# Tokens stored by residue within blocks of 128, and two groups of values computed with stationary weights

## The chip, the cores and the metric

The kernel runs on the eight cores of one Trainium2 chip. Core c computes output tokens 128c to 128c+127 and exchanges nothing with the others. The time is device time of the slowest core, in microseconds (us). TensorE (PE) multiplies, ScalarE (ACT), VectorE (DVE) and GpSimd (POOL) do elementwise work, SyncE (SP) issues the DMAs.

## The reference

One layer over 1024 tokens of 1024 features; all data is float32.

```python
h = rmsnorm(x, norm_mix_g)
a_u, a_v, b_b, b_c, b_x, c_q, c_k, c_v, d_z, gates = split(h @ w_in)
y_a = gmlp_spatial_gate(a_u, a_v, ...) @ w_a_out        # causal 128 x 128 mixing within a chunk
y_b = (b_b * causal_short_conv(b_c * b_x, b_conv)) @ w_b_out
y_c = dilated_mixture(c_q, c_k, c_v, rel_bias) @ w_c_out
y_d = multiscale_pool(d_z, d_w, d_scale) @ w_d_out
g = sigmoid(gates).reshape(B, S, 4, D_MODEL)
x = x + (g[0]*y_a + g[1]*y_b + g[2]*y_c + g[3]*y_d) @ w_o
x = x + square(relu(rmsnorm(x, norm_ff_g) @ w_ff1)) @ w_ff2
return rmsnorm(x, final_g)
```

`dilated_mixture` has three groups of four heads of 64: (window, step) = (128, 1), (512, 4), (2048, 16). In group 1 query t sees keys t, t-4, ... of its own residue mod 4; in group 2 keys t-16, t-32 and so on, back to the start.

## The kernel before

Each core gets the last 1024 tokens up to its own 128 (`WIN`), features on partitions, in natural order (`x_raw`). ScalarE and DVE split the scaled features into a high and a low part, `feat[:, 0]` and `feat[:, 1]`, and each product is three fp32r matmuls: high x high, weights low x high, weights high x low. Weights come as 142 units of 512 KB (the first two in eight pieces) through 8 raw slots; ScalarE copies a unit to `w_hi` (L1347), DVE (first 640 columns, L898) and POOL (last 384, L377) subtract to get `w_lo`, in 5 slots. A slot is refilled when TensorE's mark in `FREED_BY` is reached. SP issues raw unit u when the low parts of unit u-8 are done. The order of all work is written out by hand (`MARKS`), the engines meet through semaphores, and each engine keeps to its order.

In order: the head computes group 2's values "V2" (L502 to L508; eight steps of k), features as stationary operand, weights moving, during the loading of x. Token tiles are `row_tile(i)`: for group 2, residue r and half h of the window, 128 tokens four apart; for group 1, 128 tokens of a residue among the last 640. Then the sums of squares (L515), the row factors (DVE L967 to L984: gathers from PSUM, a diagonal written in the order of tokens, L980 and L984, and a broadcast by matmul, L580), group 2's queries, group 1's keys (`keys1`), and group 2's keys taken back through the weights (`taken_back`, QK_k), whose scores S2_k read the features at every fourth token (L626 to L628). With the last of them go six matmuls for the bias by distance (L613). DVE scales it to `dist_sb`, SP writes it to `dist_scratch` in DRAM (L335: 4 heads x 32 rows x 416, three times), issues five weight units, waits for those writes, reads the bias back in 16 DMAs (L344, L348) and goes on with the weights at unit 26, which belongs to group 0's keys (K0). On TensorE the first two gates (G0_0, G0_1: gates 0), group 1's values "V1" (units 16 and 17, both held until its end), the next two (gates 1) and K0 follow; then queries, the far part of the attention, and per head scores (L689 to L693), minimum (L1098), exponent (L1461) and transposes, among the near units D, Bc, Bx (144 tokens: own and 16 before, scaled at L1117). Then the branches, the merge, the projection and the feed-forward part.

Group 2's q is stored by residue (r, i); a few copies (`perm`, `natural`) go between the two orders.

## Time and profile before

| | |
|---|---|
| median of 3 runs | 388.73 us (388.09 to 394.63) |
| span of the profiled execution (slowest core, core 3) | 389.5 us |
| spans of all cores | 384.3 to 389.5 us |
| TensorE busy | 351.9 us (90%) |
| DVE busy | 292.7 us (75%) |
| POOL busy | 226.5 us (58%) |
| ScalarE busy | 207.9 us (53%) |
| read from DRAM | 82.14 MB, 214 GB/s over the span |

A busy TensorE counts an issued matmul up to its modelled end, so two neighbours overlap; the pace of a stream is the distance between two starts. The engines' rows, the DMA's landing times and the stretches below are all of core 3.

### The profile page before, as it was taken

What the parts mean: (1) busy time and instruction counts of PE and PEld (TensorE: products, weight loads), DVE (VectorE), ACT (ScalarE), POOL (GpSimd) and SP (SyncE); (2) the same over time, 40 slices, a digit from 0 to 9 for tenths busy, and PEclk for the clock granted to TensorE, in tenths of its full rate; (3) what the DMA queues carried; (4) which work ended last, traced back from release to release, by engine and by line L of the source; (5) the groups of instructions that cost most, each with busy time, mean ns of one, the idle gap of its engine ahead of it and who ended that gap; (6) DMA issues with size and microseconds to landing.
All of it is one profiled execution on the core that took longest, in us unless ns stands there. A gap on an engine that the chain in (4) does not pass through costs nothing.

```text
span 389.5 us, 5563 instructions; the slowest of 8 cores (384.3 to 389.5 us)
## 1 busy us (share of the span) xinstructions
PE 351.9 (90%) x1918; PEld 301.1 (77%) x1918; DVE 292.7 (75%) x386; ACT 207.9 (53%) x277; POOL 226.5 (58%) x167
## 2 busy tenths in 40 slices
PE   1999998999999999888998968878799999998992
PEld 1999998999789998867787946556588877766882
DVE  1896049521863039799789989999878988999996
ACT  3991037211290066673663547655477875687571
POOL 0004024100384039694866457599789999999894
PEclk9999999999899999999998999999699999999998
DMA  6999303410345689778997533787989999899901
GB/s 188 308 297 291 118 20 98 157 54 2 114 105 133 137 225 313 259 254 257 250 329 252 166 117 131 260 296 237 300 272 317 303 336 314 299 318 320 358 34 55
DMA packets 26658, 83.66 MB, mean 215 GB/s; under 512 B 3431, under 2 KB 6759, under 8 KB 26632
## 3 DMA queue, kind: packets, MB, share of 16 engines
q1 hardware_dynamic: 26632, 83.31, 67.0%
q8 instruction: 16, 0.26, 0.3%
q14 instruction: 10, 0.08, 0.1%
HBM read 82.14 MB, written 1.16 MB: 214 GB/s over the span
## 4 chain that ended last, share of the span: by engine, by line
PE 49%; DVE 38%; issue 5%; ACT 5%; DMA 1%; SPq 0%; ACTq 0%; DVEq 0%
DVE w_lo L898 24%; PE banks L485 8%; PE banks L486 8%; PE banks L487 8%; PE banks L502 4%; PE banks L505 4%; PE banks L508 4%; ACT w_hi L1347 3%; PE banks L626 2%; PE banks L628 2%; PE banks L627 2%; DMA w_raw<-in_w 1%; PE banks L731 1%; DVE bias L1066 1%; DVE late L1215 1%
## 5 line engine op out<-in xcount | busy, mean ns | idle before, releaser
L377 POOL TENSOR_TENSOR w_lo<-w_raw,w_hi 128x384 fp32r<-128x384 f32 x140 | 207.5, 1511 | 128.9 <-ACT w_hi L1347 128.8
L898 DVE TENSOR_TENSOR w_lo<-w_raw,w_hi 128x640 fp32r<-128x640 f32 x140 | 181.8, 1335 | 60.5 <-ACT w_hi L1347 58.8
L1347 ACT ACTIVATE w_hi<-w_raw 128x1024 fp32r<-128x1024 f32 x140 | 140.9, 1052 | 55.9 <-PE banks L487 26.0
L485 PE MATMUL banks<-w_hi,features 128*128 128x512 f32 (+1 forms) x336 | 125.5, 374 | 10.5 <-DVE w_lo L898 8.4
L487 PE MATMUL banks<-w_hi,features 128*128 128x512 f32 (+1 forms) x336 | 120.3, 358 | 0.0
L486 PE MATMUL banks<-w_lo,features 128*128 128x512 f32 (+1 forms) x336 | 120.2, 358 | 0.0
L485 PEld LDWEIGHTS banks<-w_hi,features 128*128 128x128 f32 x336 | 68.7, 204 | 31.8 <-issue 16.3
L487 PEld LDWEIGHTS banks<-w_hi,features 128*128 128x128 f32 x336 | 68.8, 205 | 8.1
L486 PEld LDWEIGHTS banks<-w_lo,features 128*128 128x128 f32 x336 | 68.8, 205 | 5.5 <-issue 0.2
L502 PE MATMUL banks<-w_hi,features 128*128 128x256 f32 x64 | 17.8, 402 | 7.9 <-DVE w_hi L943 7.9
L502 PEld LDWEIGHTS banks<-w_hi,features 128*128 128x128 f32 x64 | 16.5, 330 | 7.9 <-DVE w_hi L943 7.9
L1015 DVE TENSOR_TENSOR qk<-banks,qk 128x512 fp32r<-128x512 f32 x8 | 5.5, 692 | 17.8 <-ACT qk L1429 17.8
L505 PE MATMUL banks<-w_lo,features 128*128 128x256 f32 x64 | 17.6, 400 | 0.0
L1390 ACT ACTIVATE v<-banks,rs_columns 128x256 f32<-128x256 f32 x7 | 3.0, 472 | 27.2 <-PE banks L487 27.2
L505 PEld LDWEIGHTS banks<-w_lo,features 128*128 128x128 f32 x64 | 16.5, 331 | 0.0
L508 PE MATMUL banks<-w_hi,features 128*128 128x256 f32 x64 | 16.2, 400 | 0.0
L1556 ACT ACTIVATE tail<-tail 128x512 f32<-128x512 f32 x8 | 5.1, 632 | 20.4 <-DVE tail L1299 20.4
L1429 ACT ACTIVATE qk<-banks 128x512 fp32r<-128x512 f32 x8 | 4.8, 595 | 20.7 <-PE banks L594 20.7
L508 PEld LDWEIGHTS banks<-w_hi,features 128*128 128x128 f32 x64 | 15.7, 330 | 0.0
L478 PE MATMUL banks<-features,w_hi 128*128 128x320 f32 (+1 forms) x48 | 14.6, 304 | 0.2 <-POOL w_lo L377 0.2
L480 PE MATMUL banks<-features,w_hi 128*128 128x320 f32 (+1 forms) x48 | 14.4, 300 | 0.0
L479 PE MATMUL banks<-features,w_lo 128*128 128x320 f32 (+1 forms) x48 | 14.4, 300 | 0.0
(227 smaller groups left out, 440.4 us busy)
## 6 DMA issues: line engine op xcount, KB each, us to landing
w_raw<-in_w SPq DMA_DIRECT2D x140, 512.0 KB, 5.8
x_raw<-in_xT SPq DMA_DIRECT2D x7, 512.0 KB, 9.7
w_raw<-in_w SPq DMA_DIRECT2D x8, 128.0 KB, 8.3
dist_scratch<-dist_sb SPq DMA_DIRECT2D x3, 208.0 KB
x_raw<-in_xT SPq DMA_DIRECT2D x2, 256.0 KB, 4.3
bias<-dist_scratch SPq DMA_DIRECT2D x4, 128.0 KB, 3.9
bias<-dist_scratch SPq DMA_DIRECT2D x8, 64.0 KB, 4.4
tail<-in_x_own SPq DMA_DIRECT2D x1, 512.0 KB, 8.3
```

The costliest lines, as they stand in the source:

```text
L377: pool.tensor_tensor(w_lo[:, s, c], w_raw[:, raw, c], w_hi[:, s, c].bitcast(F32), ALU.subtract).then_inc(w_lo_pool, 1)
L478: pe.matmul(dst, w_hi[:, s, c], feat[:, 0, k, toks], start=k == 0, stop=False)
L479: pe.matmul(dst, w_lo[:, s, c], feat[:, 0, k, toks], start=False, stop=False)
L480: return pe.matmul(dst, w_hi[:, s, c], feat[:, 1, k, toks], start=False, stop=k == KT - 1)
L485: pe.matmul(dst, act(0), w_hi[:, s, c], start=first, stop=False)
L486: pe.matmul(dst, act(0), w_lo[:, s, c], start=False, stop=False)
L487: return pe.matmul(dst, act(1), w_hi[:, s, c], start=False, stop=last)
L502: pe.matmul(dst, feat[:, 0, k, toks], w_hi[:, s, c], start=k == 0 and h == 0, stop=False)
L505: pe.matmul(dst, feat[:, 0, k, toks], w_lo[:, s, c], start=False, stop=False)
L508: mm = pe.matmul(dst, feat[:, 1, k, toks], w_hi[:, s, c], start=False, stop=k == KT - 1 and i >= 4)
L898: dve.tensor_tensor(w_lo[:, s, c], w_raw[:, raw, c], w_hi[:, s, c].bitcast(F32), ALU.subtract).then_inc(w_lo_dve, 1)
L1347: act.activation(w_hi[:, s, :], w_raw[:, raw, :], ACT.Copy).then_inc(w_hi_done, 1)
```

## The change

The window's tokens are stored, within each block of 128, as 4 residues of 32 steps: position 32r + i of a block holds token 4i + r of it. The output rows come back in this order and are put right on the host, as the inputs are. The features get 16 more columns, a copy of the 16 tokens before the own block (`halo_set`), so that the near units read one run of 144.

Group 2's values are computed turned (`v2T`): weights stationary, two blocks of 128 channels, moving 512 packed tokens; then copied by ScalarE by residue and half, and turned by 16 transposes (V2T_0 to V2T_3), with the row factor applied in the second copy. Group 1's values likewise: 5 blocks in two cuts of 384 and 256 tokens, scaled by DVE into `v1T` in an order by residue, 10 transposes (V1T_0 to V1T_2). Unit 16 is now free after the first block of channels. Group 2's scores read the features by `residue(...)`: eight runs of 32. The four gathers for group 1 are gone. Where natural order matters (near scalings, group 0's keys, pool means, convolution, probabilities, spatial mask) elementwise operations permute: the near scalings are two each, kT0 is two, the mask is four operations on 32 partitions, the minimum of the scores is left in PSUM and ScalarE's exponent writes the permuted ring.

```diff
+BLOCKS = WIN // P
+RES, STEP = 4, P // 4
+COLS = WIN + HALO
...
-MARKS += [*gate_parts(0, 0), *gate_parts(0, 1), "V1_0", "V1_1", "V1", *gate_parts(1, 0), *gate_parts(1, 1),
+MARKS += [*gate_parts(0, 0), "V2T_0", "V2T_1", *gate_parts(0, 1), "V2T_2", "V2T_3", "V1.0", "V1", *gate_parts(1, 0),
+          "V1T_0", "V1T_1", "V1T_2", *gate_parts(1, 1),
...
-    if _m in ("V2", "V1", "V0", f"QK_{KT - 1}"):
+    if _m in ("V2", "V0", f"QK_{KT - 1}"):
         UNITS += [("K2" if _m[0] == "Q" else _m, _i, _m) for _i in range(2)]
-    elif _work in ("K1", "K0", "Q_0", "Q_1", "Q_2", "A", "D", "Bc", "Bx", "Bb") or _m[0] in "GYEF" or _m[:2] == "wo":
+    elif _work in ("K1", "V1", "K0", "Q_0", "Q_1", "Q_2", "A", "D", "Bc", "Bx", "Bb") or _m[0] in "GYEF" or _m[:2] == "wo":
...
+        def residue(ap, r, first=0, last=BLOCKS):
+
+            return ap[:, first * P:last * P].rearrange("p (g r i) -> p r g i", r=RES, i=STEP)[:, r]
+
+        def rows_of(ap, i):
+
+            if i < R_V2:
+                return ap[:, OWN - P + i * P:OWN + i * P]
+            r, h = divmod(i - R_V2, 2)
+            return residue(ap, r, h * BLOCKS // 2, (h + 1) * BLOCKS // 2)
...
-            pool.affine_select(out=ws_sb, in_=ws_sb, compare_op=ALU.is_ge, fill=0.0, base=0,
-                               pattern=[[0, 4], [1, P]], channel_multiplier=-1).then_inc(ws_masked, 1)
+            for r in range(RES):
+                rows = slice(STEP * r, STEP * r + STEP)
+                held = ws_sb[rows].rearrange("p g (r i) -> p g r i", r=RES)
+                pool.wait_ge(*((conv_ready, 1) if r == 0 else (ws_masked, r)))
+                pool.affine_select(out=held, in_=held, compare_op=ALU.is_ge, fill=0.0, base=-r,
+                                   pattern=[[0, 4], [1, RES], [RES, STEP]], channel_multiplier=-RES).then_inc(ws_masked, 1)
+            pool.wait_ge(ws_masked, RES)
...
-            read_by[0:4] = [(v_set, r + 1) for r in range(4)]
+            read_by[0:4] = [(v2T_set, i + 1) for i in range(4)]
             for k in range(KT):
                 pe.wait_ge(head_hi, k + 1)
-                s, c = k // 4, slice(k % 4 * WIDTH, (k % 4 + 1) * WIDTH)
-                spots = [(bank(r)[:, h * WIDTH:(h + 1) * WIDTH], row_tile(R_V2 + 2 * r + h)) for h in range(2) for r in range(4)]
+                s, c = k // 4, lambda blk: slice(k % 4 * WIDTH + blk * P, k % 4 * WIDTH + (blk + 1) * P)
+                toks = lambda h: slice(h * HALF, (h + 1) * HALF)
                 for h in range(2):
                     if h == 0 and k == 0:
                         pe.wait_ge(h_first, 1)
                     else:
                         pe.wait_ge(h_hi, k + 1)
-                    for dst, toks in spots[4 * h:4 * h + 4]:
-                        pe.matmul(dst, feat[:, 0, k, toks], w_hi[:, s, c], start=k == 0 and h == 0, stop=False)
-                    pe.wait_ge(head_lo, k + 1)
-                    for dst, toks in spots[4 * h:4 * h + 4]:
-                        pe.matmul(dst, feat[:, 0, k, toks], w_lo[:, s, c], start=False, stop=False)
+                    for blk in range(2):
+                        pe.matmul(bank(2 * blk + h), w_hi[:, s, c(blk)], feat[:, 0, k, toks(h)], start=k == 0, stop=False)
+                pe.wait_ge(head_lo, k + 1)
+                for h in range(2):
+                    for blk in range(2):
+                        pe.matmul(bank(2 * blk + h), w_lo[:, s, c(blk)], feat[:, 0, k, toks(h)], start=False, stop=False)
                 pe.wait_ge(h_lo, k + 1)
-                for i, (dst, toks) in enumerate(spots):
-                    mm = pe.matmul(dst, feat[:, 1, k, toks], w_hi[:, s, c], start=False, stop=k == KT - 1 and i >= 4)
+                for h in range(2):
+                    for blk in range(2):
+                        mm = pe.matmul(bank(2 * blk + h), w_hi[:, s, c(blk)], feat[:, 1, k, toks(h)], start=False, stop=k == KT - 1)
...
-                    toks = slice(r, WIN, 4)
-                    pe.matmul(dst, qk[:, k % 2, 0, r, :], feat[:, 0, k, toks], start=k == 0, stop=False)
-                    pe.matmul(dst, qk[:, k % 2, 0, r, :], feat[:, 1, k, toks], start=False, stop=False)
-                    mm = pe.matmul(dst, qk[:, k % 2, 1, r, :], feat[:, 0, k, toks], start=False, stop=k == KT - 1)
+                    toks = lambda part_: residue(feat[:, part_, k, :], r)
+                    pe.matmul(dst, qk[:, k % 2, 0, r, :], toks(0), start=k == 0, stop=False)
+                    pe.matmul(dst, qk[:, k % 2, 0, r, :], toks(1), start=False, stop=False)
+                    mm = pe.matmul(dst, qk[:, k % 2, 1, r, :], toks(0), start=False, stop=k == KT - 1)
...
+            def values_turned(name, count, src, tiles):
+                dst = take(name, v_set, count)
+                for j, tile in enumerate(tiles):
+                    for blk in range(2):
+                        at = j * WIDTH + blk * P
+                        mm = pe.transpose(dst[:, at:at + P], src[:, blk, tile * P:(tile + 1) * P], ident[:])
+                done(mm, name)
+
+            def values1(blk, name):
+                u = U["V1", blk]
+                weights(u)
+                for i in range(2):
+                    dst = take(f"V1_{blk}{i}", v1T_set, 2 * blk + i + 1)
+                    toks = slice(V1_CUTS[i], V1_CUTS[i + 1])
+                    for k in range(KT):
+                        mm = by_weights(dst[:, 0:toks.stop - toks.start], u, tile_cols(k), toks, k)
+                done(mm, name)
+
             gate(0, 0)
-
+            pe.wait_ge(v2T_set, 4)
+            values_turned("V2T_0", 1, v2T, (0, 1))
+            values_turned("V2T_1", 2, v2T, (2, 3))
             gate(0, 1)
-
-            tiles1 = [row_tile(R_V1 + r) for r in range(4)]
-            values("V1", "V1_0", tiles1[0:2], 5)
-            values("V1", "V1_1", tiles1[2:4], 6)
-            values("V1", "V1", [own], 7)
+            values_turned("V2T_2", 3, v2T, (4, 5))
+            values_turned("V2T_3", 4, v2T, (6, 7))
+            for blk, name in enumerate(parts("V1", 2)):
+                values1(blk, name)
 
             gate(1, 0)
+            pe.wait_ge(v1T_set, 4)
+            values_turned("V1T_0", 5, v1T, (0, 1))
+            values_turned("V1T_1", 6, v1T, (2, 3))
+            values_turned("V1T_2", 7, v1T, (4,))
...
-            for i in range(R_V1, R_ALL):
-                ins = gather(i, rs_b[:], rsc)
-            ins.then_inc(rsc_set, 1)
...
+            def scaled_values1(blk):
+
+                for g in range(K1_TOKENS // P - 1):
+                    i, at = (0, g * P) if g < 3 else (1, 0)
+                    by_key = lambda ap: ap.rearrange("p (r a b) -> p r b a", r=RES, b=RES)
+                    t = slice(WIN - K1_TOKENS + g * P, WIN - K1_TOKENS + (g + 1) * P)
+                    dst = v1T[:, blk, 0:K1_TOKENS - P].rearrange("p (r b g a) -> p g r b a", r=RES, b=RES, g=4)[:, g]
+                    ins = dve.tensor_tensor(dst, by_key(bank(BANK[f"V1_{blk}{i}"])[:, at:at + P]), by_key(rs_b[:, t]), ALU.mult)
+                    if g == 2:
+                        ins.then_inc(v1T_set, 1)
+                dve.tensor_tensor(v1T[:, blk, K1_TOKENS - P:], bank(BANK[f"V1_{blk}1"])[:, P:2 * P], rs_b[:, own], ALU.mult).then_inc(v1T_set, 1)
+
+            for blk, mark in enumerate(parts("V1", 2)):
+                reached(dve, mark)
+                scaled_values1(blk)
+                refill(mark)
+            refill(*gate_parts(1, 0))
...
-            dve.tensor_tensor(kT0[:], bank(BANK["K0"]).rearrange("p (a b) -> p a b", a=2),
-                              rs_b[:, WIN - K0_TOKENS:].unsqueeze(1).to_broadcast([P, 2, K0_TOKENS]), ALU.mult).then_inc(kT_set, 1)
+            by_block = lambda ap: ap.rearrange("p (g r i) -> p g r i", g=2, r=RES)
+            for blk in range(2):
+                ins = dve.tensor_tensor(kT0[:, blk, :].rearrange("p (g i r) -> p g r i", g=2, r=RES), by_block(bank(BANK["K0"])[:, blk * K0_TOKENS:(blk + 1) * K0_TOKENS]),
+                                        by_block(rs_b[:, WIN - K0_TOKENS:]), ALU.mult)
+            ins.then_inc(kT_set, 1)
...
-                if h >= 2:
-                    reached(dve, f"PT_{h - 2}")
-                dve.tensor_tensor_reduce(out=p_ring[h % 2], in0=bank(BANK[f"S_{h}"]), in1=bias[:, h, :], scale=-DH ** -0.5,
+                dve.tensor_tensor_reduce(out=bank(BANK[f"S_{h}"]), in0=bank(BANK[f"S_{h}"]), in1=bias[:, h, :], scale=-DH ** -0.5,
...
-                return dve.tensor_tensor(dst, dst, rs_b[:, toks].unsqueeze(1).to_broadcast([P, 2, n]), ALU.mult)
+                apart = lambda ap: ap.rearrange("p a (r i) -> p a r i", r=RES)
+                dve.tensor_tensor(dst[:, :, 0:HALO].rearrange("p a (i r) -> p a r i", r=RES), apart(near_raw[:, :, P:NEAR]),
+                                  rs_b[:, OWN - P:OWN].rearrange("p (r i) -> p r i", r=RES)[:, :, STEP - HALO // RES:].unsqueeze(1).to_broadcast([P, 2, RES, HALO // RES]), ALU.mult)
+                return dve.tensor_tensor(dst[:, :, HALO:NEAR].rearrange("p a (i r) -> p a r i", r=RES), apart(near_raw[:, :, 0:P]),
+                                         rs_b[:, own].rearrange("p (r i) -> p r i", r=RES).unsqueeze(1).to_broadcast([P, 2, RES, STEP]), ALU.mult)
...
+            act.wait_ge(h_lo, KT)
+            tails = feat[:, :, :, OWN - P:OWN].rearrange("p a k (r i) -> p (a k) r i", r=RES)[:, :, :, STEP - HALO // RES:]
+            act.activation(feat[:, :, :, WIN:COLS].rearrange("p a k (r i) -> p (a k) r i", r=RES), tails.bitcast(F32), ACT.Copy).then_inc(halo_set, 1)
...
-            for r in range(4):
+            for blk in range(2):
                 for h in range(2):
-                    i = 2 * r + h
-                    ins = act.activation(v2[:, i, :], bank(r)[:, h * WIDTH:(h + 1) * WIDTH], ACT.Copy, scale=rsc[:, R_V2 + i:R_V2 + i + 1])
-                ins.then_inc(v_set, 1)
+                    act.activation(v2T[:, blk, :].rearrange("p (r h g i) -> p h r g i", r=RES, h=2, i=STEP)[:, h],
+                                   bank(2 * blk + h).rearrange("p (g r i) -> p r g i", r=RES, i=STEP), ACT.Copy).then_inc(v2T_set, 1)
...
+            values("V2T_0", v2[:, 0:2, :], (R_V2, R_V2 + 1))
+            values("V2T_1", v2[:, 2:4, :], (R_V2 + 2, R_V2 + 3))
             gate(0, 1)
-            act.wait_ge(rsc_set, 3)
-            values("V1_0", v1[:, 0:2, :], (R_V1, R_V1 + 1))
-            values("V1_1", v1[:, 2:4, :], (R_V1 + 2, R_V1 + 3))
-            values("V1", v1[:, 4:5, :], (R_OWN,))
-            refill("V1")
+            values("V2T_2", v2[:, 4:6, :], (R_V2 + 4, R_V2 + 5))
+            values("V2T_3", v2[:, 6:8, :], (R_V2 + 6, R_V2 + 7))
+            refill(*parts("V1", 2))
 
             gate(1, 0)
+            values("V1T_0", v1[:, 0:2, :], (None, None))
+            values("V1T_1", v1[:, 2:4, :], (None, None))
+            values("V1T_2", v1[:, 4:5, :], (None,))
...
-                act.activation(p_ring[h % 2], p_ring[h % 2], ACT.Exp, scale=-1.0, bias=amax[:, h:h + 1], accum_out=den[:, h:h + 1]).then_inc(p_ready, 1)
+                if h >= 2:
+                    reached(act, f"PT_{h - 2}")
+                held = p_ring[h % 2].rearrange("p (c r i) -> p c i r", i=STEP, r=RES)
+                act.activation(held, bank(BANK[f"S_{h}"]).rearrange("p (c i r) -> p c i r", i=STEP, r=RES), ACT.Exp, scale=-1.0, bias=amax[:, h:h + 1], accum_out=den[:, h:h + 1]).then_inc(p_ready, 1)
...
+        window = window.reshape(BLOCKS, P, D)[:, stored].reshape(WIN, D)
```

How rows moved, from the instruction lists. On TensorE in the head, before: the last step of k (`w_hi` and `w_lo` move, `features` stand) and the sums.

```order
L502 MATMUL banks<-w_hi,features 128x256 x4
L505 MATMUL banks<-w_lo,features 128x256 x4
L502 MATMUL banks<-w_hi,features 128x256 x4
L505 MATMUL banks<-w_lo,features 128x256 x4
L508 MATMUL banks<-w_hi,features 128x256 x8
L515 MATMUL banks<-sqacc,ones 128x512 x2
```

The same place of TensorE after the change.

```order
L521 MATMUL banks<-features,w_hi 128x512 x4
L525 MATMUL banks<-features,w_lo 128x512 x4
L529 MATMUL banks<-features,w_hi 128x512 x4
L536 MATMUL banks<-sqacc,ones 128x512 x2
L504 MATMUL banks<-w_hi,features 128x256
```

The step's 24 matmuls of 256 columns have become 12 of 512, with the operands' places changed. On DVE from the last scores of group 2 to the bias, before (`dist_sb` is the distance table, `p` the far scores).

```order
L898 TENSOR_TENSOR w_lo<-w_raw,w_hi 128x640 x2
L967 ISA squares,rs_columns<-rs_b,ident 128x128
L967 ISA rs_columns 128x1
...
L1032 TENSOR_SCALAR dist_sb<-banks 4x416 x3
L1037 TENSOR_TENSOR p<-banks,rs_b 128x256 x4
L898 TENSOR_TENSOR w_lo<-w_raw,w_hi 128x640 x18
L1044 TENSOR_TENSOR bias<-bias,pen_b 128x256
```

The same place of DVE after the change.

```order
L943 TENSOR_TENSOR w_lo<-w_raw,w_hi 128x640 x2
L1073 TENSOR_SCALAR dist_sb<-banks 4x416 x3
L1078 TENSOR_TENSOR p<-banks,rs_b 128x256 x4
L943 TENSOR_TENSOR w_lo<-w_raw,w_hi 128x640 x8
L1089 TENSOR_TENSOR v1T<-banks,rs_b 128x16x8 x4
L1092 TENSOR_TENSOR v1T<-banks,rs_b 128x128
L943 TENSOR_TENSOR w_lo<-w_raw,w_hi 128x640
L1089 TENSOR_TENSOR v1T<-banks,rs_b 128x16x8 x4
L1092 TENSOR_TENSOR v1T<-banks,rs_b 128x128
L943 TENSOR_TENSOR w_lo<-w_raw,w_hi 128x640 x9
L1103 TENSOR_TENSOR bias<-bias,pen_b 128x256
```

The gathers ahead of the distances are gone, and the 18 low parts ahead of the bias stand around two sets of scaled values.

## Rows read from the trace of the kernel before

**Rows 1.** Busy time in stretches of core 3 (x: instructions; PEclk: granted clock).
```profile
core 3: us, PE busy (x) PEld busy (x) DVE busy (x) ACT busy (x) POOL busy (x), PEclk, DMA share, GB/s
7.80:52.90 45.10, 45.03 (x193) 45.03 (x194) 25.73 (x28) 21.26 (x26) 4.91 (x3) 1.00 0.75 231
...
103.50:105.90 2.40, 2.40 (x7) 1.91 (x7) 2.40 (x6) 0.00 (x0) 0.00 (x0) 0.52 0.61 226
...
115.40:140.66 25.26, 25.26 (x122) 25.26 (x121) 4.64 (x3) 3.62 (x7) 5.50 (x4) 1.00 0.60 141
140.66:160.80 20.14, 19.91 (x124) 17.70 (x123) 17.36 (x19) 13.60 (x21) 15.70 (x10) 1.00 0.98 308
...
180.00:280.00 100.00, 84.87 (x535) 66.03 (x534) 92.99 (x134) 57.20 (x79) 71.27 (x61) 0.95 0.73 235
```

**Rows 2.** Timeline of TensorE: start, duration, line, operation, count.
```profile
47.26 1.09 PE L502 MATMUL banks<-w_hi,features 128*128 128x256 f32 x4
...
52.86 1.88 PE L515 MATMUL banks<-sqacc,ones 128*128 128x512 f32 x4
...
54.93 0.28 PE L485 MATMUL banks<-w_hi,features 128*128 128x256 f32 x1
55.05 0.28 PE L486 MATMUL banks<-w_lo,features 128*128 128x256 f32 x1
...
65.66 1.20 PE L580 MATMUL banks<-diag,ones_r 128*128 128x512 f32 x4 [1.01 <-DVE diag L984]
...
96.70 0.42 PE L627 MATMUL banks<-features,qk 128*128 128x256 f32 x1
96.93 0.42 PE L628 MATMUL banks<-features,qk 128*128 128x256 f32 x1
...
140.90 0.40 PE L486 MATMUL banks<-w_lo,features 128*128 128x512 f32 x1
141.13 0.39 PE L487 MATMUL banks<-w_hi,features 128*128 128x512 f32 x1
...
173.34 1.04 PE L671 MATMUL banks<-ident,p 128*128 128x128 f32 x8
```

**Rows 3.** Timeline of DVE around the head, and after unit 30's low part.
```profile
27.25 1.29 DVE L949 SCALAR_TENSOR_TENSOR features<-x_raw,cols_sb,features 128x1024 fp32r<-128x1024 f32 x1
28.44 3.19 DVE L935 TENSOR_TENSOR sqacc<-sqacc,squares 128x1024 f32<-128x1024 f32 x2
31.55 3.91 DVE L898 TENSOR_TENSOR w_lo<-w_raw,w_hi 128x640 fp32r<-128x640 f32 x3
...
61.94 3.66 DVE L984 SCALAR_TENSOR_TENSOR diag<-ident,rs_columns,diag 128x128 fp32r<-128x128 f32 x8
...
157.11 1.24 DVE L1044 TENSOR_TENSOR bias<-bias,pen_b 128x256 f32<-128x256 f32 x1
```

**Rows 4.** Groups of instructions by line (busy us, mean ns, idle before them).
```profile
L377 POOL TENSOR_TENSOR w_lo<-w_raw,w_hi 128x384 fp32r<-128x384 f32 x140 | 207.5, 1511 | 128.9 <-ACT w_hi L1347 128.8
...
L1347 ACT ACTIVATE w_hi<-w_raw 128x1024 fp32r<-128x1024 f32 x140 | 140.9, 1052 | 55.9 <-PE banks L487 26.0 <-PE banks L508 22.2 <-DMA w_raw<-in_w 3.3
...
L1037 DVE TENSOR_TENSOR p<-banks,rs_b 128x256 f32<-128x256 f32 x4 | 2.1, 588 | 0.0
...
L1117 DVE TENSOR_TENSOR late<-late,rs_b 128x288 f32<-128x288 f32 x3 | 1.3, 446 | 0.0
```

**Rows 5.** Timeline of SP's DMA issues.
```profile
104.11 3.55 SPq L335 DMA_DIRECT2D dist_scratch<-dist_sb  x3
...
130.39 7.08 SPq L344 DMA_DIRECT2D bias<-dist_scratch  x12
...
139.49 0.83 SPq L312 DMA_DIRECT2D w_raw<-in_w  x2
```

**Rows 6.** Landing time of weight issues: at 109.1 us, then at 139.5 us.
```profile
DMA to landing us min/median/max: 23.1/23.1/23.1
...
DMA to landing us min/median/max: 5.2/5.2/5.2
```

129 lines of the change are left out of this document (62 added, 67 removed), and 2 rows, old and new, of the table BANK.

## The prediction

> **What bounds the kernel now.** I read the busy time by stage first [rows 1]. Up to 160 us TensorE is busy almost without a gap; after it DVE and POOL, which cut each 512 KB unit of weights into its low part, set the pace. POOL's piece of a unit takes 1.51 us in the mean [rows 4], ScalarE copies the unit first, and six moving streams of 512 columns use it up in about 1.37 us. So the early TensorE time is worth its full length only as long as units keep arriving.
>
> The timeline of TensorE [rows 2] tells what that early time consists of. The last of eight steps over the features starts at 47.26 and the sums follow at 52.86: 24 matmuls of 256 columns in 5.60 us, 0.233 us each. Their stationary operand is every fourth token. A matmul as wide with packed operands is followed by the next after 0.12 us (54.93, 55.05), and one of 512 columns after 0.23 us (140.90, 141.13). The group 2 scores have packed weights but moving columns four tokens apart, and are also 0.23 us apart (96.70, 96.93). Reading every fourth fp32 costs twice the time on either side of the array. The group 1 values, 115.40 to 140.66 [rows 1], are 96 such matmuls and 24 packed ones.
>
> **The front: values of group 2.** Instead of 24 x 256 columns a step streams 12 x 512, packed: 12 x 0.228 = 2.73 us, or 21.9 for eight, against 45.0 [rows 1]. But ScalarE and DVE produce the features. DVE's last low feature ends at 28.5 and its last sum of squares at 31.6 [rows 3]; these are not touched. TensorE would end near 30.4 (21.9 us, and 0.7 of waits in the first step) and stand for the sums until 31.7. The sums come 21.2 us earlier.
>
> What comes next was hidden and now is not. DVE is at low parts of units 2 to 4 until 35.5 [rows 3], then does unit 5 (0.8 taken, 1.3 by the same row) and only then gathers the row factors, makes the diagonal and releases the broadcast matmul at 65.66 [rows 2], 10.7 us after its gathers began. That gives 47.0. The 16 diagonal writes go from every fourth column to runs of 32; the second eight take 3.66 us [rows 3], 0.46 each, where 288 packed products take 0.45 [rows 4]. If they fall to 0.25 and the first eight in proportion, 2.5 us go: bounds 44.5 and 47.0. I take 45.3, with TensorE ready at 43.5 (11.8 us after the sums, as now). The ScalarE evictions of v2T, four of 512 for eight of 256, lie beside this. Gain so far 65.66 - 45.3 = 20.3 (18.6 to 21.1).
>
> **The scores of group 2.** 96 matmuls at 0.233 read runs of 32 tokens, 128 tokens apart. Bounds: 0.233 (no gain) and 0.12 (packed). A run has one jump in 32 columns instead of one at every column, so it is nearest to packed: 96 x 0.113 = 10.8. A step is then 12 x 0.12 + 6 x 0.12 = 2.16 us; the ScalarE copy and the DVE difference between a taken-back key and its scores, 512 columns each, still fit into it (1024 columns take ScalarE 1.05 [rows 4]). The first gate would start at 103.5 - 20.3 - 10.8 = 72.4.
>
> Here the Trainium skill speaks against the change: SBUF — State Buffer, section Door 1, says that reads may stride without cost up to a 16-byte line, four fp32. By that rule the stride would not be the reason for 0.23, and the runs would bring 0. The trace disagrees: 0.23 against 0.12 at equal width in [rows 2], where stride alone differs.
>
> **Values of group 1.** On TensorE: 24.9 us now (96 x 0.233 + 24 x 0.12); then 48 of 384 columns at about 0.174 (between 0.12 and 0.23) and 48 of 256, 14.1 us. Added are 26 transposes of 128x128 (16 of v2T, 10 of v1T); eight take 0.8 us [rows 2], so 2.6. Net 8.2 us. DVE's ten scaled evictions (about 3 us, in place of four gathers) and ScalarE's eight more value copies lie under values1, where both engines wait now.
>
> I don't expect these 8.2 us at the end, because the weights behind them are tied to something that doesn't get faster. Count t from the first gate matmul (103.5 now). SP issues the writes of dist_scratch at t = 0.6, sees them complete at 26.9, issues sixteen bias reads, and resumes the weights at 36.0 with unit 26 [rows 5]. The weights issued behind the writes crawl: unit 21 needs 23.1 us to land; unit 26 needs 5.2 [rows 6]. After the change DVE reaches the distances later against the gate, since two fast score steps cover its two low parts less: about 1.0 us later. Unit 26 lands at t = 42.2, and with copy (1.05) and low part (1.5) [rows 4] is ready at 44.8. TensorE wants it, for K0, at t = 39 to 40 (5.5 + 0.8 + 5.5 + 0.8 + 14.1 for gates 0, transposes and values, 1.0 + 11 for the turned values and gates 1). Today that is t = 48.5, so nothing is seen of it. Units 26 to 30 follow at 1.7 us each (512 KB at the 308 GB/s of [rows 1]), unit 30 lands at 49.0, and DVE, which now ends its low part at t = 53.6 (157.11) [rows 3], would end it at 51.6. So 8.2 us shrink to 2.0 (bounds 0 and 8.2).
>
> The Trainium skill, DMA: Bandwidth & Descriptors, section on why a DMA increments its semaphore by 16, says that the slowest dimension sets over how many engines a copy spreads; dist_scratch has 4 there. By that rule the write stays on four engines at any load, and the 26 us stay; the landing times agree.
>
> **Behind it.** From 180 to 280 us DVE is busy for 93 of 100 [rows 1], so added DVE time counts. A 256-element product at stride four takes 0.588, a packed one of 288 takes 0.446 [rows 4]. Each of the three near scalings becomes such a strided one and a small halo one: +0.35 each. kT0 is written in two strided pieces: +0.5. The pool means read strided, four times 0 to 0.25. The turned queries are cheaper by 0.2. The four narrow mask operations on POOL for one (+1.5) end long before the spatial matmul. The score chain now keeps its minimum in PSUM and ScalarE writes strided, +0.1 to 0.3 per head, partly visible. Sum +2.0, bounds 0 and 5. The feed-forward part is unchanged.
>
> **Sum.** 389.5 - 20.3 - 10.8 - 2.0 + 2.0 = 358.4. The 389.5 is the profiled execution's own span, 0.8 over the median of the runs (388.7); on the runs' scale the forecast is 357.6, and so are the times below.
>
> **Rivals.**
> (A) The runs are no faster than the stride. Nothing in the trace reads runs of 32; for it speaks only that every jump has a price. All else holds: 357.6 + 10.8 = 368.4.
> (B) Supply does not bind: the dist writes finish sooner or the later units catch up, since POOL and DVE start the region with one more unit ready. Then group 1's 8.2 us stay: 357.6 - 6.2 = 351.4.
> (C) Strided elementwise work costs more than its rows say, on DVE where it binds: 18 such operations at 0.4 us more give 7.2: 364.8.
> (D) Slower than before. The granted clock fell to 0.52 at 103.50 to 105.90 [rows 1], and 512 columns then stand at the 1.2 GHz level, at nearly twice the time. If the denser array work were answered with that level over long stretches, each such us costs almost half a us; it decides from about 70 us on. Against it: from 140.66 to 160.80, the densest stretch, the clock is 1.00.
> (E) The order of tokens gives no shorter head because something else in it binds. The producers of the features are done at 31.6 [rows 3]; I see nothing for it. Near 380 to 389.
>
> **Chances.** Forecast 0.62, A 0.09, B 0.12, C 0.12, D 0.02, E 0.03. The forecast's own bounds are 353 to 363. The range from 350.5 to 366.5 takes in B and C and leaves out A, D, E and the far ends. About 2% either way is what a measurement of this kernel can tell from no change. Faster by over that (under 381) holds in the forecast, A, B, C and part of E: 0.96; within 0.02; slower 0.02.
>
> **What the new profile would show.** Sums at 31.7, and a gap on TensorE between the first key half and the broadcast of 1 to 3 us. Scores 0.12 apart; 0.23 means A. A TensorE wait of 3 to 5 us at K0's first matmul, released by a low part whose unit landed late, and landings of 18 to 23 us for the units behind the dist writes; no wait there means B. More than 3 us of added DVE time between unit 31 and the first projection means C. A clock of 0.5 over tens of us means D. The prediction fails if the head doesn't end near 31.7: two thirds of the gain hang on it.

## The result, and the profile after

| | before | after |
|---|---|---|
| median of the runs, us | 388.7 (388.1 to 389.3) | 364.2 (362.7 to 365.0) |
| profiled execution: slowest core, us | 389.5 (core 3) | 362.0 (core 2) |
| median of the eight cores' spans, us | 385.3 | 359.8 |

The chip has a slower state, in which one run before took 394.6 us; medians here and below leave out runs in it. The ratio is 0.9346, with a 95% interval of 0.9315 to 0.9376: 24.5 us between the medians, against 31.1 forecast. The time, 364.2, lies inside the range of 350.5 to 366.5, but 1.2 us over the bounds that the forecast set for itself, 353 to 363. Between the two slowest cores lie 27.5 us, between the medians of the cores 25.5: the row groups ahead of the prediction are from a core that was itself 4.2 us over the median core.

The timeline of TensorE after the change, core 2 (start, duration, operands, count; in brackets the idle time before and what ended it), answers to [rows 2]:

```profile
28.60 1.09 PE L521 MATMUL banks<-features,w_hi 128*128 128x512 f32 x4
...
30.46 1.10 PE L529 MATMUL banks<-features,w_hi 128*128 128x512 f32 x4
31.60 1.99 PE L536 MATMUL banks<-sqacc,ones 128*128 128x512 f32 x4
...
46.35 2.07 PE L601 MATMUL banks<-diag,ones_r 128*128 128x512 f32 x4 [2.93 <-DVE diag L1028]
...
48.91 0.47 PE L498 MATMUL banks<-features,w_lo 128*128 128x320 f32 x1
49.18 0.47 PE L499 MATMUL banks<-features,w_hi 128*128 128x320 f32 x1
...
61.02 0.28 PE L648 MATMUL banks<-features,qk 128*128 128x256 f32 x1
61.14 0.28 PE L649 MATMUL banks<-features,qk 128*128 128x256 f32 x1
...
122.36 0.55 PE L497 MATMUL banks<-features,w_hi 128*128 128x256 f32 x1 [4.87 <-POOL w_lo L391]
```

The last step and the sums stand at 28.60 and 31.60: forecast 31.7. 512 packed columns follow each other after about 0.23 us, so a step takes half of what it took. TensorE didn't wait for the last sum of squares on this core, as the prediction had it do: it came later than the 30.4 forecast, as its first step, from 7.51 to 11.95, took 4.4 us and not 3.4, and each later one 2.77 and not 2.73. Then come three things that the forecast did not have at their size. The broadcast (L601) starts at 46.35 after an idle time of 2.93 us, not at 45.3. It takes 2.07 us, where four such matmuls took 1.20 in [rows 2], and the 320-column matmuls behind it are 0.27 apart (0.15 before, at 67.06). The scores (61.02, 61.14) are 0.12 apart, as forecast. At 122.36 K0 starts after a wait of 4.87 us for POOL's part of a unit: forecast 3 to 5.

What the clock did at two of these places, by the busy time of stretches of core 2 (columns: each engine's busy time and instructions, then granted clock, DMA share, GB/s):

```profile
core 2: us, PE busy (x) PEld busy (x) DVE busy (x) ACT busy (x) POOL busy (x), PEclk, DMA share, GB/s
46.30:52.00 5.70, 5.65 (x19) 5.16 (x20) 4.97 (x9) 0.76 (x2) 2.42 (x1) 0.50 0.53 193
118.00:124.00 6.00, 1.64 (x8) 1.68 (x9) 1.86 (x3) 4.56 (x9) 2.75 (x2) 0.71 1.03 358
124.00:130.00 6.00, 6.00 (x40) 6.00 (x40) 5.96 (x7) 2.32 (x4) 5.18 (x4) 0.72 0.96 319
```

From 46.3 to 52.0 TensorE is busy and has half its clock, the 1.2 GHz level; from 118 to 130, around and behind the wait at K0, it has 0.71 and 0.72. These two are means: by half microseconds it is 0.50 from 120.5 to 127 and 1.00 on either side. The timeline of DVE:

```profile
31.47 5.45 DVE L943 TENSOR_TENSOR w_lo<-w_raw,w_hi 128x640 fp32r<-128x640 f32 x4
36.84 0.28 DVE L1011 CUSTOM_DVE_ANT_0 squares<-banks,ident 128x128 f32<-128x128 f32 x1
...
40.94 2.42 DVE L1024 TENSOR_SCALAR diag<-ident,rs_columns 128x128 fp32r<-128x128 f32 x8
43.40 2.90 DVE L1028 SCALAR_TENSOR_TENSOR diag<-ident,rs_columns,diag 128x128 fp32r<-128x128 f32 x8
...
106.81 0.83 DVE L943 TENSOR_TENSOR w_lo<-w_raw,w_hi 128x640 fp32r<-128x640 f32 x1 [9.28 <-ACT w_hi L1408]
...
120.53 0.82 DVE L943 TENSOR_TENSOR w_lo<-w_raw,w_hi 128x640 fp32r<-128x640 f32 x1 [5.01 <-ACT w_hi L1408]
122.84 5.47 DVE L943 TENSOR_TENSOR w_lo<-w_raw,w_hi 128x640 fp32r<-128x640 f32 x4 [1.48 <-ACT w_hi L1408]
128.24 1.22 DVE L1103 TENSOR_TENSOR bias<-bias,pen_b 128x256 f32<-128x256 f32 x1
...
177.24 0.20 DVE L1177 TENSOR_TENSOR late<-near_raw,rs_b 128x32 f32<-128x32 f32 x1
177.34 0.61 DVE L1179 TENSOR_TENSOR late<-near_raw,rs_b 128x256 f32<-128x256 f32 x1
```

Four low parts run to 36.8, as forecast; then gathers, factors, and the two passes over the diagonals at 2.42 and 2.90 us. DVE idles 9.28 us up to 106.81, waiting for ScalarE's copies, which wait for units. The last low parts end at 128.24, where the far bias is added (157.11 in [rows 3]). L1177 and L1179 are a near scaling: 0.20 + 0.61, for 0.45 in [rows 4].

SP's queue says why units are late, as [rows 5] did before the change:

```profile
77.34 1.09 SPq L349 DMA_DIRECT2D dist_scratch<-dist_sb  x3
80.49 18.57 SPq L326 DMA_DIRECT2D w_raw<-in_w  x5
104.48 6.46 SPq L358 DMA_DIRECT2D bias<-dist_scratch  x12
110.99 1.82 SPq L362 DMA_DIRECT2D bias<-dist_scratch  x4
112.92 16.67 SPq L326 DMA_DIRECT2D w_raw<-in_w  x13
```

The writes of dist_scratch go out at 77.34, the reads that wait for them at 104.48, 27.1 us later (26.3 before), and the weights resume at 112.92.

**One interval sums the middle of the kernel up:** from the issue of the writes to the addition of the far bias, median of eight cores in each profile. It is read from these two timelines.

| kernel | writes' issue | to far bias |
|---|---|---|
| before | 102.7 | 52.9 |
| before, writes spread | 102.8 | 52.9 |
| after | 75.6 | 51.0 |
| after, less work in values of group 1 | 75.2 | 51.0 |
| after, scores at stride four | 85.1 | 50.6 |
| after, head at stride four | 93.6 | 50.4 |
| after, new order at the row factors | 73.7 | 51.0 |
| after, writes spread | 76.4 | 40.9 |
| after, writes spread, less work in values of group 1 | 74.5 | 37.8 |

"Writes spread" stands for writes whose source lies on 128 partitions (experiment 1).

### The profile page after: what moved, and what is told of

Its sections match the earlier page's. It is cut to its first block, busy times and chain, and to the rows that moved or that the text cites. A ratio compares the mean times of both kernels' runs of the same rounds, so it can differ in the third digit from the quotient of the medians.

```text
span 362.0 us, 5373 instructions; the slowest of 8 cores (358.6 to 362.0 us)
## 1 busy us (share of the span) xinstructions
PE 319.3 (88%) x1824; PEld 262.5 (73%) x1824; DVE 289.9 (80%) x392; ACT 210.9 (58%) x282; POOL 231.3 (64%) x170
## 4 chain that ended last, share of the span: by engine, by line
DVE 47%; PE 23%; DMA 11%; issue 7%; ACT 7%; SPq 3%; ACTq 0%; DVEq 0%
DVE w_lo L943 28%; DMA dist_scratch<-dist_sb 7%; ACT w_hi L1408 4%; PE banks L504 4%; PE banks L505 3%; PE banks L506 3%; DVE sqacc L980 2%; DMA x_raw<-in_xT 2%; PE banks L775 2%; DMA w_raw<-in_w 2%; DVE features L994 2%; SPq L358 2%; DVE late L1276 1%; DVE bias L1128 1%; DVE tail L1360 1%
## 5 line engine op out<-in xcount | busy, mean ns | idle before, releaser
L1408 ACT ACTIVATE w_hi<-w_raw 128x1024 fp32r<-128x1024 f32 x140 | 141.8, 1055 | 51.4 <-DMA w_raw<-in_w 24.8
L504 PE MATMUL banks<-w_hi,features 128*128 128x512 f32 (+1 forms) x296 | 111.1, 375 | 10.3 <-DVE w_lo L943 8.4
L505 PE MATMUL banks<-w_lo,features 128*128 128x512 f32 (+1 forms) x296 | 105.0, 355 | 0.0
L506 PE MATMUL banks<-w_hi,features 128*128 128x512 f32 (+1 forms) x296 | 104.9, 354 | 0.0
L504 PEld LDWEIGHTS banks<-w_hi,features 128*128 128x128 f32 x296 | 56.2, 190 | 34.0 <-issue 16.4
L506 PEld LDWEIGHTS banks<-w_hi,features 128*128 128x128 f32 x296 | 56.2, 190 | 8.2
L505 PEld LDWEIGHTS banks<-w_lo,features 128*128 128x128 f32 x296 | 56.4, 191 | 4.9
L497 PE MATMUL banks<-features,w_hi 128*128 128x320 f32 (+2 forms) x80 | 26.5, 331 | 4.9 <-POOL w_lo L391 4.9
L498 PE MATMUL banks<-features,w_lo 128*128 128x320 f32 (+2 forms) x80 | 26.1, 326 | 0.0
L499 PE MATMUL banks<-features,w_hi 128*128 128x320 f32 (+2 forms) x80 | 25.8, 323 | 0.0
L497 PEld LDWEIGHTS banks<-features,w_hi 128*128 128x128 f32 x80 | 16.9, 211 | 5.3 <-ACT v L1454 5.3
L498 PEld LDWEIGHTS banks<-features,w_lo 128*128 128x128 f32 x80 | 16.9, 211 | 0.0
L499 PEld LDWEIGHTS banks<-features,w_hi 128*128 128x128 f32 x80 | 16.8, 210 | 0.0
L775 PE MATMUL banks<-features,w_hi 128*128 128x288 f32 x48 | 14.2, 383 | 0.0
L521 PEld LDWEIGHTS banks<-features,w_hi 128*128 128x128 f32 x32 | 6.3, 203 | 8.8 <-DVE w_hi L988 6.9
L994 DVE SCALAR_TENSOR_TENSOR features<-x_raw,cols_sb,features 128x1024 fp32r<-128x1024 f32 x8 | 10.3, 1282 | 2.7 <-ACT features L1435 2.6
```

What stands on the lines that cost most here:

```text
L497: pe.matmul(dst, w_hi[:, s, c], feat[:, 0, k, toks], start=k == 0, stop=False)
L498: pe.matmul(dst, w_lo[:, s, c], feat[:, 0, k, toks], start=False, stop=False)
L499: return pe.matmul(dst, w_hi[:, s, c], feat[:, 1, k, toks], start=False, stop=k == KT - 1)
L504: pe.matmul(dst, act(0), w_hi[:, s, c], start=first, stop=False)
L505: pe.matmul(dst, act(0), w_lo[:, s, c], start=False, stop=False)
L506: return pe.matmul(dst, act(1), w_hi[:, s, c], start=False, stop=last)
```

## The experiments

Each is timed beside the kernel before on its chip, so ratios compare; a difference of 0.01 is 3.9 us.

**1. The writes from 128 source partitions.** The distances are computed for 128 rows, each head 32 times, so that a write has 128 source partitions, not four that are read 32 times. The destination stays as it is: four heads of 32 rows.

```diff
-psum[0:HEADS, ...], rel_parts[:, i, g * HEADS:(g + 1) * HEADS]
+psum[:, ...], rel_parts[:, i, g * HEADS:(g + 1) * HEADS].rearrange("p h j -> p (h j)")
-dist_sb[:, g, :].unsqueeze(1).to_broadcast([HEADS, 32, DIST])
+dist_sb[:, g, :]
```

> The changed kernel, with one edit: the distances are computed on 128 partitions (each head 32 times) and each of the three writes of dist_scratch takes 128 source partitions of one row, in place of four source partitions with 32 repeats. Same bytes (0.64 MB). Theory S (the old writes use few DMA engines, and the weights queued behind them land 18 to 25 us late): the bias reads start within 10 us of the writes' issue, not 27; units behind land in 4 to 8 us; TensorE's idle time between 107 and 124 us (5.4 us on the traced core) and the 1.2 GHz stretch behind it (12 us at 0.72, worth 3.4) go, and the time falls from 364.2 to 355 to 359. Rival B (bytes or the reads hold the queue, not the engines): nothing moves, 363 to 365. Rival L (low parts on DVE and POOL are the next wait at once): the landings are short but the time falls by at most 2, to 362 to 364.

Measured: 353.9 us, ratio 0.9106 (0.9072 to 0.9139), 10 us less than after the change. SP's timeline:

```profile
78.07 1.91 SPq L347 DMA_DIRECT2D dist_scratch<-dist_sb  x3
81.33 8.43 SPq L324 DMA_DIRECT2D w_raw<-in_w  x5
89.82 6.63 SPq L356 DMA_DIRECT2D bias<-dist_scratch  x12
96.49 2.14 SPq L360 DMA_DIRECT2D bias<-dist_scratch  x4
98.73 42.52 SPq L324 DMA_DIRECT2D w_raw<-in_w  x23
```

The reads start 11.8 us after the writes' issue, not 27. Up to 10 was expected; what is left are the five weights issued between, 81.33 to 89.76, each of which waits for a free slot. The landings of units from 74 to 130 us, first after the change, then with the spread writes (count, KB, median us):

```profile
w_raw<-in_w SPq DMA_DIRECT2D x20, 512.0 KB, 9.0
```

```profile
w_raw<-in_w SPq DMA_DIRECT2D x23, 512.0 KB, 5.2
```

The longest took 25.2 and 8.8 us. TensorE's waits of 30 to 160 us with the spread writes (total, times, longest) hold no K0:

```profile
PE banks L599 <- DVE diag L1026: 2.9, 1, 2.9
PE banks L502 <- DVE w_lo L941: 1.5, 2, 1.3
PE banks L723 <- DVE pt L1142: 1.0, 1, 1.0
PE banks L534 <- DVE sqacc L978: 0.5, 1, 0.5
```

And the granted clock from 100 to 136 us is 1.00 on all eight cores, where after the change it lies between 0.50 and 0.83 in 118 to 124 us on every core. The clock and the landings are as theory S said, B and L fall; the time is 1.1 us under its 355.

One premise of S was not what the edit changed. Two stretches in which little but the writes was under way, after the change and then with the spread writes (core 2 of each, columns as above):

```profile
80.50:83.50 3.00, 3.00 (x19) 2.56 (x18) 1.78 (x2) 2.97 (x4) 3.00 (x2) 1.00 0.23 26
81.50:83.00 1.50, 1.50 (x11) 1.28 (x10) 1.13 (x2) 1.48 (x2) 1.50 (x2) 1.00 0.26 95
```

The DMA share is 0.23 and 0.26, about four of sixteen engines (0.25), in both. What rose is the rate, from 26 to 95 GB/s; the 639 KB of the three writes take 24.6 us at the one and 6.7 at the other, by division. The kernel before shows the same pair: 0.23 and 26 GB/s from 106.0 to 111.5 (core 3), 0.24 and 89 with spread writes from 105.5 to 109.0 (core 6). So the edit did not use more engines, it made the same number faster, by reading from 128 partitions in place of four. Whether the small number of partitions or the 32 repeats of each had slowed them was not tried.

> The changed kernel with the spread dist_scratch writes once more, beside the unaltered one on the same chip. Theory S as before: 9 to 11 us less than the unaltered one, 353 to 355, and no stretch at 1.2 GHz at 118 to 124 us on any core, where the unaltered one has it on all.

The kernel beside it on the same chip:

> The changed kernel once more, unaltered, beside the next two on one chip. All theories: 364, within 1.5.

Measured: 355.8 (0.9113) and 364.4 (0.9338), 8.8 us apart by the ratios, 8.6 by the medians, a little less than expected; the clock as expected on all 16 cores.

**2. The same edit in the kernel before.**

> The kernel before, with the same edit of the dist_scratch writes. Theory S: before the change TensorE wanted unit 26 at 48.5 us after the first gate matmul and it was ready at 44.8, so the writes cost little there: 0 to 3 us less than before, 386 to 389. Rival (the slow writes cost both kernels the same): the gain equals that of the changed kernel with this edit, 5 to 9 us, 380 to 384.

Measured: 389.4, ratio 1.0011 (0.9987 to 1.0035): nothing. Units landed after 5.7 us (8.4 before), and the interval stayed 52.9. The slow writes cost the old kernel nothing and the new one about 9 us (9.3 and 8.8 by the ratios). This is the cover that the change took away.

**3. Less work in the values of group 1**, with slow and with spread writes.

```diff
-                pe.matmul(dst, w_lo[:, s, c], feat[:, 0, k, toks], start=False, stop=False)
+                if low:
+                    pe.matmul(dst, w_lo[:, s, c], feat[:, 0, k, toks], start=False, stop=False)
```

> The changed kernel without the products of the low weights in the values of group 1 (16 matmuls of 384 and 16 of 256 columns left out, so the values lack that part): TensorE has 16 x (0.174 + 0.12) = 4.7 us less there. Theory S (the units behind the writes set the time): at most 1 us of it reaches the end, 363 to 364.5, and the wait at K0 grows by about 4. Rival N (TensorE sets the time there): 359.5, within 1.

Measured: 365.1, ratio 0.9383 (0.934 to 0.9427): no gain, and 0.6 us over the 363 to 364.5. TensorE's waits of 100 to 130 us:

```profile
PE banks L497 <- POOL w_lo L391: 5.3, 1, 5.3
PE banks L505 <- DVE w_lo L944: 4.8, 1, 4.8
```

The wait at K0 did not grow; the 4.7 us came back one step earlier, as a new wait of 4.8 for a gate's unit, also late. Where the wait would go was the miss, that nothing is gained was not.

> The changed kernel with the spread dist_scratch writes, and without the low-weight products in the values of group 1 (so the values lack that part): 4.7 us of TensorE less than the run with the spread writes alone (353.9). Theory S: with the units no longer late, TensorE time counts there: 2.5 to 4.7 us less, 349 to 351.5. Rival L (the next bound is the low parts on DVE and POOL): 0 to 1 us less, 353 to 354.

Measured: 350.1, ratio 0.898 (0.8957 to 0.9003): 3.8 us by the medians, 4.9 by the ratios. The same 4.7 us are worth nothing behind the slow writes and nearly all without them.

**4. The scores at stride four.**

```diff
-toks = lambda part_: residue(feat[:, part_, k, :], r)
+toks = lambda part_: feat[:, part_, k, r:WIN:RES]
```

> The changed kernel, but the 96 score matmuls of group 2 read their 256 moving columns four apart over the whole window, not in runs of 32 (so other tokens are scored). My theory: 0.233 in place of 0.12 us each, 10.8 us more on the path, 375 (374 to 376). Rival: the DVE and ScalarE copies between a taken-back key and its scores already set the 2.16 us step, and part of the 10.8 is hidden: 368 to 372. Rival from the Trainium skill, SBUF - State Buffer, section Door 1: strides up to four fp32 are free: 364.

Measured: 371.9, ratio 0.9575 (0.9536 to 0.9615): 8.9 us over the changed kernel by the ratios, 7.7 by the medians, less than the 10.8. The time falls into the range of the first rival, 368 to 372, but the timeline doesn't bear out its mechanism. TensorE, same tiles and widths as at 61.02:

```profile
67.40 0.41 PE L647 MATMUL banks<-features,qk 128*128 128x256 f32 x1
67.63 0.41 PE L648 MATMUL banks<-features,qk 128*128 128x256 f32 x1
```

The matmuls are 0.23 apart. A step takes 3.51 us on the cores at full clock (3.59 on this one, which is at 0.81) against 2.16, so 10.8 more in eight, all of the 10.8. Nothing hides in the steps. The rest is given back behind them: here the writes go out at 85.65, 1.2 us ahead of the first gate matmul (86.85), in the changed kernel at 77.34, 1.4 behind it (75.95), because the fast steps no longer cover two low parts of DVE. So the faster scores are worth their length less some 2.5 us.

The sentence of the Trainium skill (SBUF — State Buffer, section Door 1) that up to four fp32 of stride are free would have given no difference; by this run the 8.9 us decide against it for TensorE's moving operand. The sentence ahead of it there says that accesses to the same 16-byte line have full bandwidth and that each one that crosses to a new line pays. At stride four every fp32 is on a new line, and in a run of 32 four share one: that sentence agrees with 0.23 and 0.12, and the prediction had read only the other.

The pace at stride four doesn't follow the granted clock. On this core it is 0.81 from 58 to 84 us, and the scores are 0.23 apart as on core 0 at 1.00; in the kernel before, core 0 has 0.50 from 100.0 to 103, and its last scores there are 0.23 to 0.24 apart too, while the packed 512 columns of the gate behind them are 0.40 to 0.43 apart for 0.23. So before the change a fall of the clock cost nothing on these scores, and packing them is also what gives it a price.

**5. The head at stride four:** 24 moving operands of 256 for 12 of 512.

```diff
-toks = lambda h: slice(h * HALF, (h + 1) * HALF)
+toks = lambda r: slice(r, WIN, RES)
```

> The changed kernel, but the values of group 2 stream the tokens as 24 matmuls of 256 columns four apart in place of 12 of 512 packed (so they come in another order into the values). Theory: each of the 24 takes 0.233, a step 5.6 us, the sums come at about 53 in place of 31.6; the wait at the broadcast shrinks to about 1, so 19 us more, 382 to 384. Rival (ScalarE and DVE, which make the features, set the steps): under 10 us more, 364 to 374.

The step here also waits for both halves of the features before its first matmul. Measured: 381.5, ratio 0.9788 (0.9756 to 0.982): 17.2 us by the ratios. TensorE:

```profile
49.56 2.05 PE L519 MATMUL banks<-features,w_lo 128*128 128x256 f32 x8
51.42 2.04 PE L519 MATMUL banks<-features,w_hi 128*128 128x256 f32 x8
53.28 1.91 PE L537 MATMUL banks<-sqacc,ones 128*128 128x512 f32 x4
...
65.32 0.97 PE L602 MATMUL banks<-diag,ones_r 128*128 128x512 f32 x3 [0.31 <-DVE diag L1029]
```

8 matmuls take 1.86 us, a step 5.6, and the broadcast starts at 65.32, 19.0 later than 46.35. From 66 to 69 us the granted clock is 1.00 on four cores and 0.86 to 0.89 on four, where from 46 to 52 the changed kernel has 0.50 to 0.90 on five of eight; the two us between 19.0 and 17.2 fit that (experiment 6), and lie under the 382 to 384 that I expected. The producers of the features did not bind.

**6. The wait before the broadcast, and the clock behind it.** First, DVE's low parts of units 4 to 6 behind the gathers:

> The changed kernel, with DVE's order at the start of the row factors changed: low parts of units 4, 5 and 6 go behind the gathers (unit 4 into the wait for the square root, units 5 and 6 behind the diagonals). My theory: the gathers begin at about 34.2 in place of 36.8, the diagonals are ready at about 44.3, TensorE's 2.9 us wait before the broadcast goes (a wait of about 1.2 for unit 4 appears ahead of the first key half), the broadcast starts 1.5 to 2 us earlier and with no stretch at 1.2 GHz behind it: 360.5 to 362.7 against 364.2. Rival: units 5 and 6 then come late for TensorE and the 2 us are lost again: 364.

Measured: 363.0, ratio 0.9306 (0.9284 to 0.9329), between the theory's 360.5 to 362.7 and the rival's 364. The gathers started at 34.90 in place of 36.84, but the broadcast only at 46.12. ScalarE's timeline:

```profile
37.32 1.06 ACT L1408 ACTIVATE w_hi<-w_raw 128x1024 fp32r<-128x1024 f32 x1 [3.97 <-DMA w_raw<-in_w]
38.28 0.20 ACT L1447 ACTIVATE rel_parts<-rel_sb 33x12 fp32r<-33x12 f32 x1
38.38 1.23 ACT L1448 ACTIVATE onehot_r<-onehot_sb 33x1248 fp32r<-33x1248 f32 x1
39.52 0.19 ACT L1419 ACTIVATE rs_steps<-rs_steps 128x10 f32<-128x10 f32 x1
```

Its copy of unit 6 waited 3.97 us for the transfer, the one-hot copy (L1448) followed, and only then the square root (L1419) that DVE needed. A wait that I hadn't seen took the place of the one removed. Second, the wait filled with work:

```diff
+            for i in range(22):
+                pe.matmul(bank(BANK["rs_b"], WIDTH), feat[:, 1, i % KT, 0:P], feat[:, 0, i % KT, 0:WIDTH], start=True, stop=True)
             pe.wait_ge(diag_set, 1)
```

> The changed kernel, with 22 matmuls of 256 columns more (2.6 us) that fill TensorE's wait of 2.9 us before the broadcast of the row factors; their result is overwritten. Nothing else moves, and the broadcast can't start earlier. Theory C (the wait brings the 1.2 GHz stretch that follows on five of eight cores, 46 to 52 us, where it costs about 2.4 us): the clock stays at 1.00 there on all cores and the distances are 2 to 2.5 us earlier on those: 362 to 363.5. Rival (the fall of the clock has nothing to do with the wait): the clock of 46 to 52 falls as before, 364.2.

Measured: 362.9, ratio 0.932 (0.9296 to 0.9344). The clock was not at 1.00 on all cores: four were, from 46 to 52, but the other four had 0.81 from 41.5 to 47.5, the filled stretch included; the chip of this job showed such stretches at 0.81 elsewhere too. But none of the eight fell to 0.50 between 44 and 56, and from the broadcast to the writes' issue all eight take 28.2 to 28.4 us, where the changed kernel takes 28.3 on the three cores that keep their clock and 29.9 to 31.0 on five. That speaks for theory C; the stretches at 0.81 keep it from being clean. Third, the order mended, with the root ahead of unit 6 (ScalarE) and units 7 and 8 behind the copy of the broadcast (DVE):

```diff
-            refill("V2")
+            high(SLOTS)
 ...
+            root(0, rs_steps[:, 0, :], rs_steps[:, 1, :])
+            high(SLOTS + 1)
             act.activation(onehot_r[:], onehot_sb[:], ACT.Copy).then_inc(onehot_set, 1)
-            root(0, rs_steps[:, 0, :], rs_steps[:, 1, :])
```

> The changed kernel with the new order at the row factors alone (root ahead of unit 6 and the one-hot copy on ScalarE, low parts of units 5 to 8 behind the diagonals and the broadcast's copy on DVE), with the slow dist_scratch writes as they are. Theory: the broadcast starts at about 45, the clock stays at 1.00 from 40 to 56 us on all eight cores, SP issues the writes at 73.3 to 74.5 on all cores (74.1 to 78.8 in two profiles of the changed kernel), and as the writes and all behind them start that much earlier, the slowest core gains 2 to 3.5 us: 361 to 362.5 against 364.5; the wait at K0 and the 1.2 GHz stretch at 118 to 124 us stay as they are. Rival: the slow writes absorb it, as they did the shorter values of group 1: 364 to 365.

Measured: 361.9, ratio 0.9308 (0.9272 to 0.9344); writes' issue at 72.8 to 75.1 on the eight cores. The gain is 1.5 us by the ratios and 2.4 by the medians, where 2 to 3.5 was expected, and the interval overlaps that of the changed kernel.

> The changed kernel with the spread dist_scratch writes and a new order at the row factors. The trace of the first reordering showed why it missed: ScalarE's square root stood behind its copy of unit 6, which waited 4.0 us for its DMA, and behind the 1.2 us one-hot copy, and DVE then had four low parts ahead of the broadcast's copy. Now ScalarE takes the root ahead of unit 6 and of the one-hot copy, and DVE's low parts of units 7 and 8 go behind the copy and the low part of the queries. Theory: root ready at about 37.8, diagonals at 44.3, broadcast at 45.0 (46.35 now), copy right behind it: 1 to 1.5 us less than the spread writes alone, 2 to 3.5 less if the stretch at 1.2 GHz behind TensorE's wait goes too: 350.5 to 352.5 against 353.9. Rival: unit 6 or 7 now comes late for the taken-back keys, nothing is gained: 353.5 to 355.

Measured: 353.0, ratio 0.9058 (0.9 to 0.9115), beside 0.9113 for the spread writes alone on that chip. The medians of the runs are 353.0 and 355.8, the slowest cores of the profiles 349.2 and 353.7; the intervals of the ratios overlap, and 353.0 lies between the theory's range and the rival's. It is the fastest version here, 3% under the changed kernel. TensorE, core 0:

```profile
37.84 0.41 PE L495 MATMUL banks<-features,w_hi 128*128 128x320 f32 x1 [1.45 <-DVE w_lo L941]
...
44.97 1.14 PE L599 MATMUL banks<-diag,ones_r 128*128 128x512 f32 x4
```

A wait of 1.45 us for unit 4 stands ahead of the first key half, and the broadcast starts without one, where it took 2.93 us.

**The clock, over the profiles.** In five profiles the wait before the broadcast is as the change left it, and no core is at 0.81 around it: after, its repeat, the spread writes twice, and less work in the values. TensorE waits 0.6 to 5.5 us there, by core. 25 of the 40 cores have a granted clock under 0.9 in 46 to 49 or 49 to 52 us, down to 0.50, and all 40 have 1.00 from 36 to 40. Put in order of the wait, none of the nine cores with 0.6 to 1.7 us fell, and 25 of the 31 with 1.75 to 5.5 did. In the three profiles with that wait gone or at 0.63 at most (first reordering, new order without and with spread writes) the clock is 1.00 from 46 to 52 on 24 of 24. These have a wait for unit 4 ahead of the first key half instead: of up to 1.46 us on 23 cores, without a fall, and of 1.90 on core 4 of the first reordering, which then has 0.50 from 40.0 to 43.3.

At K0 the waits are 4.0 to 6.2 us on all 40 cores of after, its repeat, the reorderings with slow writes and the filled wait, and the clock falls on all of them; with less work in the values it falls on seven, and the eighth waited 3.0. On the 24 with spread writes and the full values there is no such wait and no fall. So these falls follow waits of TensorE, and the length goes with them. It is not the whole rule: six cores with 2.9 to 3.3 us were spared, and in the kernel before seven of eight cores had 0.50 for some 3 us between 99.5 and 106, with TensorE busy throughout, behind the six distance matmuls on 33 rows and four columns (99.38 on core 3). Why stays open in both.

## Why the prediction was right, and where it missed

The way, the main mechanisms and the range held, but the forecast's own bounds ended at 363. The range reached 366.5 only because it took in rival C, at 364.8, whose mechanism did not come as described; that 364.2 lies in it is in part luck. On the trace's scale the forecast was 358.4 and the slowest core took 362.0. The 3.6 us by stage, core 2:

| stretch | forecast | measured | miss |
|---|---|---|---|
| sums | 31.7 | 31.6 | 0 |
| broadcast | 45.3 | 46.35 | +1.0 |
| writes' issue | 74.0 | 77.34 | +2.3 behind the broadcast |
| to far bias | 50.0 | 50.9 | +0.9 |
| far bias to end | 234.4 | 233.8 | -0.6 |

- **The head:** the sums stand where they were forecast, by luck in part: TensorE, and not DVE's sum of squares, set them on this core, and the first step that was a microsecond longer than taken made up the wait that the prediction had put there. Of "if they fall to 0.25 and the first eight in proportion, 2.5 us go", only 0.8 went: the second eight diagonal writes fell from 3.66 to 2.90. The first eight stayed as they were, at 2.42 us. From gathers to broadcast it is 9.5 us, for 10.7 before. The upper bound of 47.0 held.
- **The price of a wait that was forecast:** "a gap on TensorE between the first key half and the broadcast of 1 to 3 us" was there, but the sum took it at its length. On core 2 it brought 5.7 us at the 1.2 GHz level. From broadcast to the writes' issue core 2 takes 31.0 us, the three cores that keep their clock 28.3: the price is 2.7 there, and 1.6 on the other four, which take 29.9. Rival D, taken as a matter of dense work over long stretches with 0.02, was the wrong shape: it came in short stretches, most of them behind waits. This is the largest error on this core.
- **The scores:** 0.12 apart and 2.16 us a step, as forecast. Rival A is refuted by the timeline.
- **The values of group 1:** of "8.2 us shrink to 2.0" 1.9 came, 52.9 to 51.0 over the cores; counted from the first gate matmul, as the prediction did, it is 1.1, 53.5 to 52.4. Experiments 1 to 3 show the cause that it named, slow writes with weights behind them. (96 x 0.233 + 24 x 0.12 is 25.3 and not 24.9, so the 8.2 should have been 8.6.) That the write stays at four engines' worth of DMA was right too, but four engines need not be slow: at the same share the spread write moved 95 GB/s in place of 26. Rival B (the 8.2 stay) is refuted as things stand. Once the writes are spread it comes true with more than its price: 52.9 to 40.9, 12.0 us. The bound of 8.2 was TensorE's work alone. With the change the weights of the first half are given back midway, and DVE works on low parts during the values (with the spread writes, core 2):

```profile
98.31 1.52 DVE L941 TENSOR_TENSOR w_lo<-w_raw,w_hi 128x640 fp32r<-128x640 f32 x1
103.99 1.26 DVE L1087 TENSOR_TENSOR v1T<-banks,rs_b 128x128 f32<-128x128 f32 x4 [4.16 <-PE banks L497]
...
105.36 7.76 DVE L941 TENSOR_TENSOR w_lo<-w_raw,w_hi 128x640 fp32r<-128x640 f32 x5
```

  In the kernel before it did ten in a row behind them, 14.9 us (core 3):

```profile
142.32 14.87 DVE L898 TENSOR_TENSOR w_lo<-w_raw,w_hi 128x640 fp32r<-128x640 f32 x10 [22.28 <-ACT w_hi L1347]
```

  That this makes up the difference to 8.2 is read from the traces and was not tried by itself. The 0.9 us that "to far bias" missed by fit the second stretch at the lower clock, behind K0.
- **Behind it:** the "+2.0" was too small, and the traces in hand hid it. From the far bias to the end five of the eight cores of the kernel before take 229.1 to 229.6 us; core 3, from which the forecast was summed, took 232.4. After the change the median is 233.4: +3.8 by the medians, where core 3 against core 2 shows 1.4. That the stretch came out 0.6 under its 234.4 is these two errors against each other. All of it lies ahead of the product of branch A: 83.5 us from the far bias to that product before, 87.5 after, by the medians. DVE's busy time in this stretch rises by 2.2 on core 0 (75.6 to 77.8), which is the 2.0 taken; the rest are waits, which the sum put at nothing. A near scaling costs 0.36 more, as taken. ScalarE's exponent, taken at 0.1 to 0.3 more per head, measures 0.46 more (0.72 to 1.19); what of that is seen at the end was not tried by itself. Rival C set more than 3 us of DVE time as its sign, which 2.2 is not.
- **The scale:** of the 6.6 us between 357.6 and 364.2, 3.0 are not in the table above. The profiled execution of after took 364.1 in all with a slowest core of 362.0, so 2.1 us lie around the span. I had set before's span of 389.5 beside the median of 388.7 as if nothing did: with the same 2.1 around it, an estimate, that execution was nearly 3 us slower than the median, and part of the 31.1 us that the sum removed was never in the median. The medians of the eight cores show where:

| stretch | before | after | gain | forecast gain |
|---|---|---|---|---|
| to the sums | 51.4 | 31.7 | 19.7 | 21.2 |
| sums to broadcast | 12.8 | 14.7 | -1.9 | -0.8 |
| broadcast to writes' issue | 38.5 | 29.9 | 8.6 | 9.8 |
| writes' issue to far bias | 52.9 | 51.0 | 1.9 | 3.0 |
| far bias to end | 229.5 | 233.4 | -3.8 | -2.0 |

The gains add to 24.5 us, the forecast ones to 31.1. Core 3 came to its sums 1.5 us after the median core and took 2.9 longer in the last stretch, neither of which the change could remove.
- **By parts, from the ratios:** head 17.2 and scores 8.9 make 26.1 of 25.4 us; the values of group 1 and what the rest costs behind them come out within a microsecond of each other, which is less than these ratios can tell (1.2 us or more either way for each).

## What to carry to other kernels

When TensorE work shrinks, list what it covered: here one slow write that cost nothing before the change was worth about 9 us after it, more than what it had hidden of the change. A wait that a forecast puts on TensorE should be priced with the clock behind it and not at its length, all the more where operands have become packed. And sum from the median core, stage by stage, or say how far the core in hand stands off it.

## What the runs showed of the hardware

- Three writes of 208 KB, each from four source partitions with 32 repeats, moved 26 GB/s at a DMA share of 0.23 and held what was queued behind them: they took 27 us to complete, weights behind them up to 25. From 128 source partitions the same bytes moved at 95 GB/s at a share of 0.26, and units landed in 5.2 us in the median.
- The Trainium skill (DMA: Bandwidth & Descriptors, section on why a DMA increments its semaphore by 16) takes the number of engines of a copy from the slowest dimension of both its sides. The destination has four heads there in both versions, and the two shares, each near four of sixteen, agree. So the number of engines does not explain the difference in rate.
- The granted clock fell to 0.50 behind TensorE waits of 1.75 to 5.5 us before the broadcast on 25 of 31 cores, behind those of 4 to 6 us at K0 on all, and behind none of 0.6 to 1.7 us. In the profile of after it stayed there for 3 to 7 us each time. I had not expected it after so short a pause.
- One matmul operand in runs of 32 fp32, 128 apart, costs what a packed one costs: 0.12 us for 256 columns, against 0.23 at stride four. The 0.23 is the same at a granted clock of 1.00, 0.81 and 0.50.
- The granted clock from 170 to 340 us was 0.90 to 0.94 in the profiles of the first reordering, the filled wait and the new order, and 0.94 to 0.99 in those of after, its repeat and the spread writes. From the far bias to the end the median core took 233.4 to 233.6 us in all of them, so the time there did not follow it; DVE is busy for most of it.
